# Window attention: both key blocks joined by a minimum before the exponential, and separated by a mask after the transpose

### What does this kernel compute?

```python
def window_mask(qpos, kpos):
    qq = qpos[..., :, None]
    meta = jnp.arange(N_META) <= qq
    kk = kpos[..., None, :]
    band = (kk >= N_META) & (kk <= qq) & (qq - kk < WINDOW)
    return jnp.concatenate([meta, band], axis=-1)

def sink_attention(q, k, v, mask, sink):
    s = jnp.einsum('bnqhgd,bnchd->bnhgqc', q, k).astype(jnp.float32) * (HEAD_DIM ** -0.5)
    s = jnp.where(mask[None, :, None, None], s, NEG_BIG)
    sink_col = ...
    prob = jax.nn.softmax(jnp.concatenate([s, sink_col], axis=-1), axis=-1)[..., :-1]
    return jnp.einsum('bnhgqc,bnchd->bnqhgd', prob.astype(v.dtype), v)
```

### What was edited?

In each step the two halves of the masked, negated scores (own block and previous block) are joined by an element-wise minimum into 128 columns per head; the hidden one of each pair holds a huge value. One exponential over 128 columns gives the joined probabilities; they are turned by one transpose per head in place of two, and copied to SBUF. VectorE then multiplies the copy by a 0/1 mask of the previous block (`in_previous`, made once). The values are multiplied as own block with all joined probabilities, plus the difference of the previous and the own values (`V_diff`, made once per tile) with the masked copy. The semaphores `m_ready` and `p_placed` now count two events per step.

```diff
-        PRB = [sb(f"prb{i}", [P, 2, 2 * P]) for i in range(2)]
+        PRB = [sb(f"prb{i}", [P, 2, P]) for i in range(2)]
...
             def exps(t, j):
-                act.wait_ge(m_ready, 4 * (t.n - 1) + j + 1)
+                act.wait_ge(m_ready, 8 * (t.n - 1) + 2 * j + 2)
...
-                    act.activation(PRB[j % 2][:, i, :], SM[j % 2][:, i, META:KEYS], ACT.Exp, bias=neg_m[:, h:h + 1], scale=-1.0,
+                    act.activation(PRB[j % 2][:, i, :], SM[j % 2][:, i, META:META + P], ACT.Exp, bias=neg_m[:, h:h + 1], scale=-1.0,
                                    accum_out=row_sum[:, h:h + 1])
...
-                    act.activation(PMT[:, :], pt[:, 0, 2 * P:3 * P], ACT.Copy)
-                act.activation(PTS[:, :, :, j % 2, :], pt[:, :, 0:2 * P].rearrange("p a (b q) -> p a b q", b=2),
-                               ACT.Copy).then_inc(p_placed, 1)
+                    act.activation(PMT[:, :], pt[:, 0, P:2 * P], ACT.Copy)
+                act.activation(PTS[:, :, 0, j % 2, :], pt[:, :, 0:P], ACT.Copy).then_inc(p_placed, 1)
...
                 ins.then_inc(m_ready, 1)
+                dve.wait_ge(m_ready, 8 * (t.n - 1) + 2 * j + 1)
+                dve.tensor_tensor(SM[j % 2][:, :, META:META + P], SM[j % 2][:, :, META:META + P], SM[j % 2][:, :, META + P:KEYS],
+                                  ALU.min).then_inc(m_ready, 1)
+
+            def place_previous(t, j):
+
+                dve.wait_ge(p_placed, 8 * (t.n - 1) + 2 * j + 1)
+                dve.tensor_tensor(PTS[:, :, 1, j % 2, :], PTS[:, :, 0, j % 2, :], in_previous[:, :].unsqueeze(1).to_broadcast([P, KVH, P]),
+                                  ALU.mult).then_inc(p_placed, 1)
...
                 if first_tile(t):
                     dve.tensor_copy(V_meta[:, :], v_nat_0[0:META, :])
+                else:
+                    dve.tensor_tensor(V_diff[:, :], vals(t), V[1 - t.slot][:, :], ALU.subtract)
                 dve.tensor_copy(V[t.slot][:, :], vals(t)).then_inc(v_placed, 1)
...
+            def iteration(t0, t1, t2, last, mask):
+                denominators(last)
                 gate_plus(t0)
+                place_previous(last, 3)
                 maxima(t0, 0, mask)
                 place_v(t0)
...
+                k_stats(t1)
                 maxima(t0, 1, mask)
...
+                place_previous(t0, 0)
+                k_norm(t1)
+                o_norm(last)
                 gate_recip(t0, 0)
                 gate_recip(t0, 1)
                 maxima(t0, 2, mask)
...
+                place_previous(t0, 1)
+                q_stats(t1)
                 gate_recip(t0, 2)
...
+                q_norm(t1)
                 maxima(t0, 3, mask)
                 sink_add(t0)
+                place_previous(t0, 2)
                 gate_recip(t0, 3)
...
+                q_split(t1)
                 gate_mul(t0)
...
-                wait(pe, m_ready, 4 * (t.n - 1) + j)
+                wait(pe, m_ready, 8 * (t.n - 1) + 2 * j)
...
-                wait(pe, p_placed, 4 * (t.n - 1) + j)
+                wait(pe, p_placed, 8 * (t.n - 1) + 2 * j - 1 if j else 8 * (t.n - 1))
                 for i in range(2):
-                    pe.transpose(pt[:, i, 0:P], PRB[j % 2][:, i, 0:P], ident[:, :])
-                    ins = pe.transpose(pt[:, i, P:2 * P], PRB[j % 2][:, i, P:2 * P], ident[:, :])
+                    ins = pe.transpose(pt[:, i, 0:P], PRB[j % 2][:, i, :], ident[:, :])
...
-                pe.wait_ge(p_placed, 4 * (t.n - 1) + 2 * a + 2)
+                pe.wait_ge(p_placed, 8 * (t.n - 1) + 4 * a + 4)
...
-                        ins = pe.matmul(bank_o[c, 2 * a * P:2 * (a + 1) * P], V[block][:, c],
+                        ins = pe.matmul(bank_o[c, 2 * a * P:2 * (a + 1) * P], (V[t.slot], V_diff)[block][:, c],
                                         PTS[:, kv, block, :, :].rearrange("p g q -> p (g q)"),
```

More of the change, by code:

```diff
@@ L1254, in attention_stage @@
         row_sum, row_sum_meta = sb("row_sum", [P, AH]), sb("row_sum_meta", [P, AH])
+        in_previous, V_diff = sb("in_previous", [P, P]), sb("v_diff", [P, KVH * HD])
         sink_in, sink_e = sb("sink_in", [P, AH]), sb("sink_e", [P, AH])
@@ L1259, in attention_stage @@
         SM = [sb(f"sm{i}", [P, 2, KEYS]) for i in range(2)]
-        PRB = [sb(f"prb{i}", [P, 2, 2 * P]) for i in range(2)]
+        PRB = [sb(f"prb{i}", [P, 2, P]) for i in range(2)]
         PM = sb("pm", [P, AH, META])
+        sb = Region(nc, "a_", max(sb.at, TOP + 2 * 4 * D), FIXED)
         PTS = sb("pts", [P, KVH, 2, 2, P])
@@ L1773, in maxima @@
                 ins.then_inc(m_ready, 1)
+                dve.wait_ge(m_ready, 8 * (t.n - 1) + 2 * j + 1)
[5 more added lines that the diff above has]
+                                  ALU.mult).then_inc(p_placed, 1)
             def sink_add(t):
-                dve.wait_ge(m_ready, 4 * t.n)
+                dve.wait_ge(m_ready, 8 * t.n)
                 dve.tensor_tensor(sink_in[:, :], sink[:, :], neg_m[:, :], ALU.add).then_inc(sink_added, 1)
@@ L1843, in vector @@
             dve.wait_ge(buffers_zeroed, 2)
+            dve.wait_ge(sink_loaded, 3 * 16)
+            dve.scalar_tensor_tensor(in_previous[:, :], hidden[:, 0, META + P:KEYS], -1.0, ident[:, :], ALU.max, ALU.add)
             dve.tensor_reduce(s_block[:, :], ident[0:64, 0:64].rearrange("p (b h) -> p b h", h=AH), AX.X, ALU.add)
@@ L1898, in vector @@
             sink_add(t0)
+            place_previous(t0, 2)
             gate_recip(t0, 3)
             gate_mul(t0)
-            def iteration(t0, t1, t2, last, mask, tail=True, ahead=True, more=True):
-                if tail:
-                    denominators(last)
+            def iteration(t0, t1, t2, last, mask):
+                denominators(last)
                 gate_plus(t0)
+                place_previous(last, 3)
                 maxima(t0, 0, mask)
                 place_v(t0)
-                if ahead:
-                    k_stats(t1)
+                k_stats(t1)
                 maxima(t0, 1, mask)
[L1911 to L1914, removed]
+                place_previous(t0, 0)
+                k_norm(t1)
+                o_norm(last)
                 gate_recip(t0, 0)
@@ L1917, in iteration @@
                 maxima(t0, 2, mask)
-                if ahead:
-                    q_stats(t1)
+                place_previous(t0, 1)
+                q_stats(t1)
                 gate_recip(t0, 2)
-                if ahead:
-                    q_norm(t1)
+                q_norm(t1)
                 maxima(t0, 3, mask)
                 sink_add(t0)
+                place_previous(t0, 2)
                 gate_recip(t0, 3)
-                if ahead:
-                    q_split(t1)
+                q_split(t1)
                 gate_mul(t0)
@@ L1961, in vector @@
             denominators(t0)
+            place_previous(t0, 3)
             gate_plus(end)
@@ L1967, in vector @@
             maxima(end, 1, end.slot)
+            place_previous(end, 0)
             gate_recip(end, 0)
@@ L1971, in vector @@
             maxima(end, 2, end.slot)
+            place_previous(end, 1)
             gate_recip(end, 2)
@@ L1974, in vector @@
             sink_add(end)
+            place_previous(end, 2)
             gate_recip(end, 3)
@@ L1977, in vector @@
             yield
+            place_previous(end, 3)
             denominators(end)
@@ L2024, in turn_p @@
                 pe.wait_ge(exped, 4 * (t.n - 1) + j + 1)
-                wait(pe, p_placed, 4 * (t.n - 1) + j)
+                wait(pe, p_placed, 8 * (t.n - 1) + 2 * j - 1 if j else 8 * (t.n - 1))
                 for i in range(2):
-                    pe.transpose(pt[:, i, 0:P], PRB[j % 2][:, i, 0:P], ident[:, :])
-                    ins = pe.transpose(pt[:, i, P:2 * P], PRB[j % 2][:, i, P:2 * P], ident[:, :])
+                    ins = pe.transpose(pt[:, i, 0:P], PRB[j % 2][:, i, :], ident[:, :])
                 if j == 3:
-                    ins = pe.transpose(pt[:, 0, 2 * P:3 * P], PM[:, :, :].rearrange("p h k -> p (h k)"), ident[:, :])
+                    ins = pe.transpose(pt[:, 0, P:2 * P], PM[:, :, :].rearrange("p h k -> p (h k)"), ident[:, :])
                 ins.then_inc(p_turned, 1)
             def values(t, a):
-                pe.wait_ge(p_placed, 4 * (t.n - 1) + 2 * a + 2)
+                pe.wait_ge(p_placed, 8 * (t.n - 1) + 4 * a + 4)
                 if a == 0:
@@ L2373, in sync @@
                 load_mixed(tile(0, 1), i)
-            sp.wait_ge(attention["p_placed"], 4 * (TILES - 1))
+            sp.wait_ge(attention["p_placed"], 8 * (TILES - 1))
             load_x(tile(0, 0))
@@ L2758, in tensor @@
             yield
-            pe.wait_ge(attention["m_ready"], 4 * (TILES - 1))
+            pe.wait_ge(attention["m_ready"], 8 * (TILES - 1))
             multiply(t1, 0, 0, KT).then_inc(multiplied, 1)
@@ L2808, in tensor @@
             turn_block(n, 1, None)
-            pe.wait_ge(attention["p_placed"], 4 * (TILES - 1))
+            pe.wait_ge(attention["p_placed"], 8 * (TILES - 1))
```

### What does the profiler show before the change?

The page is one execution under the profiler, slowest core; times in us unless marked ns, Lnnn a source line. Parts: engine busy times, 40 slices in busy tenths (PEclk is TensorE's granted clock), DMA queues, the critical chain, the costliest instruction groups (busy, mean ns, idle before and its releaser), DMA issues.

```text
span 1124.6 us, 25806 instructions
## 1 busy us (share of the span) xinstructions
PE 1097.7 (98%) x9341; PEld 906.4 (81%) x9341; DVE 714.0 (63%) x1857; ACT 441.5 (39%) x1265; POOL 360.1 (32%) x420
## 2 busy tenths in 40 slices
PE   6999999999999999999989999999999999999998
PEld 4787888888888888888777888888888887778887
DVE  7867666666667676666865665566666675664443
ACT  6511212222222212224325656555666665522330
POOL 0013333333333333333532232223322336432331
PEclk9999999999999999999999999999999999999999
DMA  6742011111111111015423412111111135434431
GB/s 217 258 119 102 34 55 65 65 65 56 65 65 65 65 65 65 21 37 213 159 86 131 166 53 78 53 47 56 62 71 48 57 125 161 163 126 156 161 120 76
DMA packets 49390, 108.32 MB, mean 96 GB/s; under 512 B 5088, under 2 KB 17888, under 8 KB 49312
## 3 DMA queue, kind: packets, MB, share of 16 engines
q1 hardware_dynamic: 49328, 107.51, 27.0%
HBM read 70.23 MB, written 38.26 MB: 96 GB/s over the span
## 4 chain that ended last, share of the span: by engine, by line
PE 90%; DVE 5%; ACT 1%; issue 1%; DMA 1%; POOL 1%; SPq 0%; DVEq 0%; ACTq 0%; POOLq 0%
PE h_bank_a L967 5%; PE h_bank_b L967 5%; PE h_bank_b L969 5%; PE h_bank_b L968 5%; PE h_bank_a L969 5%; PE h_bank_a L968 5%; PE o_bank L2721 4%; PE o_bank L2723 4%; PE o_bank L2722 4%; PE h_bank_t L951 4%; PE a_bank_b L1991 3%; PE a_bank_b L1993 3%; PE a_bank_b L1992 3%; PE a_bank_a L1991 3%; PE a_bank_a L1993 3%; PE a_bank_a L1992 3%
## 5 line engine op out<-in xcount | busy, mean ns | idle before, releaser
L1771 DVE CUSTOM_DVE_ANT_0 a_sm<-a_sc,a_hidden,a_neg_sink 128x272 f32<-128x272 f32 x128 | 57.8, 488 | 80.8 <-PE a_sc L2020 80.7
L967 PE MATMUL h_bank_b<-h_w_hi,h_h_hi 128*128 128x512 f32 x256 | 106.6, 416 | 0.1
L967 PE MATMUL h_bank_a<-h_w_hi,h_h_hi 128*128 128x512 f32 x256 | 103.2, 403 | 1.1 <-DVE h_h_lo L597 0.6
L969 PE MATMUL h_bank_b<-h_w_hi,h_h_lo 128*128 128x512 f32 x256 | 101.0, 395 | 0.0
L968 PE MATMUL h_bank_b<-h_w_lo,h_h_hi 128*128 128x512 f32 x256 | 100.4, 392 | 0.0
L969 PE MATMUL h_bank_a<-h_w_hi,h_h_lo 128*128 128x512 f32 x256 | 100.0, 391 | 0.0
L968 PE MATMUL h_bank_a<-h_w_lo,h_h_hi 128*128 128x512 f32 x256 | 99.7, 389 | 0.0
L1991 PE MATMUL a_bank_a<-a_w_hi,a_h_hi 128*128 128x512 f32 (+1 forms) x208 | 77.4, 372 | 1.5 <-DVE a_w_lo L1809 0.8
L1568 ACT ACTIVATE a_prb<-a_sm,a_neg_m 128x256 f32<-128x256 f32 x128 | 64.2, 502 | 27.7 <-DVE a_neg_m L1771 25.8
L1991 PE MATMUL a_bank_b<-a_w_hi,a_h_hi 128*128 128x512 f32 (+1 forms) x200 | 74.9, 375 | 0.0
L1993 PE MATMUL a_bank_a<-a_w_hi,a_h_lo 128*128 128x512 f32 (+1 forms) x208 | 73.6, 354 | 0.0
(11 more groups left out here) (336 smaller groups left out, 3016.9 us busy)
## 6 DMA issues: line engine op xcount, KB each, us to landing
h_split<-h_h_hi SPq DMA_DIRECT2D x17, 512.0 KB, 3.0
h_split<-h_h_lo SPq DMA_DIRECT2D x17, 512.0 KB, 3.8
a_h_hi<-h_split SPq DMA_DIRECT2D x17, 512.0 KB, 3.5
a_h_lo<-h_split SPq DMA_DIRECT2D x17, 512.0 KB, 4.3
h_x<-x_prompt SPq DMA_DIRECT2D x16, 512.0 KB, 3.4
o_m<-mixed SPq DMA_DIRECT2D x16, 512.0 KB, 4.2
o_x<-x_prompt SPq DMA_DIRECT2D x16, 512.0 KB, 4.2
y_prompt<-o_x SPq DMA_DIRECT2D x16, 512.0 KB, 2.6
```

The source lines that it names most:

```text
L967: pe.matmul(out[:, :], h_hi[t.slot][:, k, :], hi, start=(k == 0), stop=False)
L969: ins = pe.matmul(out[:, :], h_lo[t.slot][:, k, :], hi, start=False, stop=(k == KT - 1))
L1771: ins = dve.tensor_tensor_reduce(SM[j % 2][:, i, :], sc[:, i, 0:KEYS], hidden[:, mask, :], -SCALE, neg_sink[:, h:h + 1], ALU.add, ALU.min, ...
```

### How long did it take before?

| what | before |
|---|---|
| median of 3 runs | 1128.2 us (1127.65 to 1130.56) |
| profiled execution, its own time | 1126.97 us |
| profiled execution, span | 1124.6 us |
| TensorE busy | 1097.7 us (98%) |
| VectorE busy | 714.0 us (63%) |
| ScalarE busy | 441.5 us (39%) |
| GpSimd busy | 360.1 us (32%) |
| TensorE's share of the chain that ended last | 90% |
| granted TensorE clock, mean | 0.997 of full speed |

### Faster or slower?

The edit cost 2.3% of the run time.

The changed kernel took 1155.5 us (median of 6 runs, 1152.19 to 1160.0) against 1128.45 us before: ratio 1.0231, 95% interval 1.0213 to 1.0249. It is slower, as forecast, but by 27 us and not by 11: the time lies above the stated range.

The account below looks back on a forecast made before the run. TensorE, always busy in the attention part, was taken to set the pace, with VectorE close behind. From 1128 us, 14 tiles at about 0.9 us more add 13 us and the ends give about 2 us back: 1139 us, between 1121 and 1150.

Parts of the forecast that it names:

- the ends of the attention part: Start and end of the attention part, filled with other work: claimed to give about 2 us back.
- the last pair of added operations: Last minimum and masked product of six added VectorE operations before the next queries' rounding; all six put at about 2.4 us.
- The transposes: TensorE, attention steps: 128 transposes fewer, at 0.11 us from start to start, save 14 us, 0.86 us a tile.
- Six added operations: VectorE, second maxima to query rounding: the longer chain delays GpSimd's remainder and TensorE's turn by about 1.15 us.
- The six add 2.4 us: VectorE's chain in each tile: six operations at about 0.35 us where the next overlaps, about 2.4 us together.
- Slack of 0.62 us before the last maxima and 0.63 us before the turn: Chain to TensorE's turn of the queries: VectorE's 0.62 us score wait and 0.63 us after GpSimd's remainder absorb added time.
- the shorter turn of the probabilities: TensorE, attention tile: one turn of the probabilities that lies on the loop gives 0.22 us back.
- the 0.9 us of the forecast: Steady attention tile: about 0.9 us longer, with TensorE idle for some 1.7 us of it; 13 us over 14 tiles.

### Why the prediction had the direction right and the size wrong

The forecast failed in two terms: the ends of the attention part, put at 2 us given back, cost some 10 us; and the last pair of added operations was put at 0.8 us and added 1.15 us. The main cause of the slowdown is that the added operations went into VectorE's queue ahead of work that TensorE waits for. In the steady tiles that work is the rounding of the next queries: 12 tiles went from 22.76 to 24.06 us each, with one gap of 1.8 us in TensorE that ends with the queries' remainder, 15.5 us of the 25.8 us by which the span grew. At the end of the attention part it is the splits of the output projection's operands. With the minimum and the masked product of each step left out, the kernel took 1115.9 us; with the same work kept and two reciprocals moved behind the rounding, it took 1133.6 us instead of 1155.5.

- *The transposes are worth their distance from start to start, 0.11 us, and not their shown 0.27 us: 0.86 us a tile, 14 us in all.* Right. With the added VectorE work left out a tile took 21.89 us, 0.87 us less than before, and the kernel 12.4 us less than before.
- *Six added operations lengthen VectorE's chain to the rounding of the queries past the idle time in it (its slacks), and TensorE's turn of the queries waits.* Right as a mechanism: that is the gap which ends on GpSimd's remainder in each steady tile, and it goes when two reciprocals are moved out of the chain.
- *The six add 2.4 us.* Too small: 2.74 us. By starts of instructions, the first two pairs (a minimum and a masked product) added 0.80 and 0.79 us, as forecast; the third pair added 1.15 us. Its minimum took 0.79 us in place of 0.42, as it has both inputs in SBUF and waited for GpSimd's query weight. Moved behind a reciprocal it took 0.36 us, and the tile 23.58 us. The Trainium skill, "SBUF — State Buffer", section "Who interferes with whom", states this: a VectorE instruction with two SBUF inputs contends with a GpSimd instruction that reads SBUF, and the later one blocks until the first is done. This case's trace agrees: the weight ended at 728.05 us and the minimum at 728.33. The trace of before showed it already: a sum of 128x8 elements beside the remainder took 1.00 us, from 721.63 to 722.63 us, and ended when that did (722.62); the next sum of that shape took 0.17 us.
- *Slack of 0.62 us before the last maxima and 0.63 us before the turn.* Near: the first gave 0.71 us; of the second 0.15 us is the step from GpSimd's end to TensorE's start, which stays, so that 0.48 us could be used. With 0.19 us given back by the shorter turn of the probabilities, a tile costs 2.74 - 0.71 - 0.48 - 0.19 = 1.36 us more by this sum and 1.30 us as measured, against the 0.9 us of the forecast. Over the 12 tiles at that pace (the forecast counted 14) that is some 5 us of the 16.5 us missed.
- *The ends, filled with other work, give 2 us back.* Wrong, and the larger part of the miss: in the profiled executions they cost 3.5 us at the start (2.9 us of it from the first turn of the queries on) and 6.8 us at the end. At the end VectorE was not free: the splits of the output projection's operands stand behind the added operations in its queue, VectorE waited up to 1.79 us in place for a copy of ScalarE, and the added operations, beside GpSimd's work for the output projection, took mostly 0.7 to 1.1 us. TensorE waited 2.90, 2.38 and 0.63 us for those splits. With the added work left out in the last two tiles alone, the stretch from the turn of tile 15 to the end took 218.7 us, where the changed kernel took 226.1 and the kernel before 219.3, and the whole kernel took 1146.5 us. At the start, the first tile's products with the values waited 1.77 us for the masked copy (0.69 us for ScalarE's copy before), and the first turn of the steady kind another 1.79 us; without the added work the part ahead of the steady tiles was 0.9 us shorter than before. No run left the work out of the first tiles alone.

### What carries over to other kernels?

An engine at 63% can still be the one that sets the pace: lay its queue out between the event that frees it and the instruction that the bottleneck waits for, and compare what is added with the slack of that chain, at the ends of a stage as well as in its steady part. An operation of VectorE with both inputs in SBUF that came up beside a GpSimd operation here ended only after that one (the minimum 0.28 us, the sum of 128x8 elements 0.01 us after it), so a forecast has to count what is left of GpSimd's operation too. Work that nothing waits for (here two reciprocals) belongs behind the chain: that alone gave back 22 of the 27 us.

### What did the hardware show that was not expected?

- The block between VectorE and GpSimd showed on both, as a longer instruction and not as idle time: the minimum was 0.42 or 0.79 us on VectorE, and GpSimd's remainder 1.29 us beside reciprocals, and 1.63 to 1.67 us when it came up during a two-input product of VectorE.
- In the changed kernel the granted clock of TensorE was 1.00 in all steady tiles, with their gaps of 1.8 us, but in the 4.5 us after the gap of 2.90 us (963.7 to 968.2 us) it was 0.62. Windows over that stretch (columns as above):

```profile
956.00:960.80 4.80, 4.79 (x29) 3.99 (x28) 2.83 (x7) 2.23 (x11) 3.75 (x3) 1.00 0.33 113
960.80:963.70 2.90, 0.00 (x1) 0.04 (x1) 2.90 (x5) 0.00 (x0) 2.74 (x3) 1.00 0.22 85
963.70:968.20 4.50, 4.50 (x15) 3.65 (x16) 2.67 (x7) 1.73 (x9) 4.20 (x5) 0.62 0.38 117
968.20:973.50 5.30, 5.30 (x31) 3.87 (x30) 4.20 (x9) 2.31 (x11) 5.00 (x5) 1.00 0.02 5
```

Matmuls of 512 columns followed one another there by 0.43 us in place of 0.23 (the level of 1.2 GHz in place of 2.4), so the stretch behind the gap took about 1.6 us more: 12 of them took 4.4 us (964.08 to 968.49) in place of 12 x 0.23 = 2.8. With the added work left out of the last two tiles there was no such gap, and the granted clock was 1.00 from 920 to 1000 us.
